# Experts' gate and up projections: one 512-column matmul for two of three 256-column products, summed in pairs afterwards

## The chip, the cores and the metric

The kernel runs on one NeuronCore of a Trainium2 chip. The metric is the device time of one execution in microseconds (us). TensorE multiplies matrices, VectorE (DVE in the rows) and ScalarE (ACT) work on elements, GpSimd (POOL) issues the gathers and scatters, SyncE (SP) issues the weight loads. TensorE appears with two rows: PE for matmuls and PEld for the loading of their stationary operand.

## The reference

The model is one hybrid layer (gated linear attention and RWKV-7), followed by a block with a short convolution and a mixture of 16 experts over 2048 tokens of width 1024. Everything is float32. The change is in the experts:

```python
def expert_choice_ffn(h, w_router, w_gate, w_up, w_down):
    B, N, D = h.shape
    cap = EC_CAPACITY_FACTOR * N // N_EXPERTS
    aff = jax.nn.softmax((h @ w_router).astype(jnp.float32), axis=-1)
    g, idx = lax.top_k(jnp.swapaxes(aff, 1, 2), cap)
    xs = jax.vmap(lambda hb, ib: hb[ib])(h, idx)
    hid = jax.nn.silu(jnp.einsum('becd,edf->becf', xs, w_gate)) * jnp.einsum('becd,edf->becf', xs, w_up)
    ys = jnp.einsum('becf,efd->becd', hid, w_down) * g[..., None].astype(h.dtype)
    return jax.vmap(lambda yb, ib: jnp.zeros((N, D), yb.dtype).at[ib.reshape(-1)].add(yb.reshape(-1, D)))(ys, idx)
```

## The kernel before

The expert loop (`experts`, from L2846) is the last stage of the program. It runs over 16 experts `e`, the first 15 in a hardware loop and the last by itself. Float32 products are made from operands split into a high and a low part of type float32r: for each product, `passes` (L2904 to L2908) issues three matmuls into the same PSUM bank: low weights times high tokens (L2906 in gate/up), high weights times low tokens (L2907), high times high (L2908). The product of the two low parts is left out.

An expert's weights come as 12 chunks of 1 MB (`CH`): chunks 0 to 7 are gate and up in turn, each with 256 of the 1024 hidden columns; chunks 8 to 11 are the down weights. SyncE loads a chunk into one of four raw buffers (`load`, L2883) once the chunk four before it has its low part. ScalarE copies a chunk into one of six high buffers (`split_hi`, L2896, instruction L2898), and VectorE subtracts that from the raw chunk into the low buffer (`split_lo`, L2900, instruction L2902). A chunk is split six chunks ahead of its use, as soon as the matmuls that read its buffer are done.

Gate/up runs over `f`, the eight blocks of 128 hidden columns, and for each over `half` (0 is gate, 1 is up) and over eight blocks `kb` of the model width: 24 matmuls of 256 columns per f and half. Results go to the first 256 columns of bank 2 * (f % 2) + half, so f and f + 2 share banks, and TensorE starts f + 2 only when the hidden tile of f is made. After gate, ScalarE takes SiLU out of the bank (L3069); after up, VectorE multiplies it by the up bank (L3120), which gives the hidden tile; ScalarE makes its high part (L3071), VectorE its low part (L3122). After each odd f, ScalarE and VectorE split two chunks, one after the other, into the buffers of the gate and up chunks of that pair of f.

Then TensorE turns the next expert's gathered tokens (`turn_tokens`, L2910, instruction L2917) into banks 0 to 3, and runs the down stage over f: 12 matmuls of 512 columns each, into banks 4 to 7. Meanwhile ScalarE and VectorE keep the turned tokens as high and low parts (L3057, L3097) and split four more chunks, one after each two f of the down stage. VectorE then copies the gates (L3136) and scales the output (L3143), and GpSimd scatters it.

Which tokens the next expert takes is made in passing: VectorE writes 16 one-hot rows (`mark`, L2818), four ahead of each f from 0 to 3; TensorE multiplies them at f = 4 (L2827), VectorE reduces the list (`keep`, L2833 and L2834), and GpSimd gathers the rows (L2966). All engines run their instructions in the order written; the only coupling is by semaphores.

Of the kernel before, what the change touches and what calls it, by code (L numbers as in the profile page):

```python
# [16 lines left out]
ALU = mybir.AluOpType  # L17
ACT = mybir.ActivationFunctionType
AX = mybir.AxisListType

P = 128
# [2824 lines left out]
def experts(nc, k, wg, wu, wd, aff, idx_all, gate_all, out):  # L2846
# [8 lines left out]
    CH, LOADED, SPLIT, W = 12, 4, 6, KD * 256  # L2855
    F32R = mybir.dt.float32r
    with Phase("ex") as ctx:
        s = semaphores(nc, ctx, ["row", "load0", "load1", "load2", "load3", "hi", "lo", "used", "turned", "x_hi", "x_lo", "gu", "silu",
                                 "hid", "hid_hi", "hid_lo", "y", "ys", "idx", "gates", "consts", "parts", "at", "now", "hot", "listed", "chosen", "gate", "first"])
        gathered = [ctx.enter_context(nc.semaphore(f"gathered{h}")) for h in range(2)]  # L2860
        sent = [ctx.enter_context(nc.semaphore(f"sent{h}")) for h in range(2)]
# [5 lines left out]
        x_hi = sb(nc, ctx, "x_hi", [P, KD, CAP], F32R)  # L2867
        x_lo = sb(nc, ctx, "x_lo", [P, KD, CAP], F32R)
# [35 lines left out]
        def passes(psum, lh, ll, rh, rl, first, last):  # L2904

            nc.tensor.matmul(psum, ll, rh, start=first, stop=False)  # L2906
            nc.tensor.matmul(psum, lh, rl, start=False, stop=False)  # L2907
            return nc.tensor.matmul(psum, lh, rh, start=False, stop=last)  # L2908

        def turn_tokens(pe, kept=None):  # L2910
            for h in range(2):
# [29 lines left out]
        with nc.Block() as block:  # L2941
# [57 lines left out]
            def _(pe):  # L2999
# [8 lines left out]
                def turn(e, last):  # L3008
                    pe.wait_ge(s["x_lo"], e * 4 + 4)
                    for f in range(KD):  # L3010
                        q = f // 2
                        if f == 4 and not last:
                            pe.wait_ge(s["ys"], e * 2 + 1)
                            made.multiply(pe, e + 1)
                        if f >= 2:
                            pe.wait_ge(s["hid"], e * KD + f - 1)
                        for half in range(2):
                            c = 2 * q + half
                            if f % 2 == 0:
                                pe.wait_ge(s["lo"], e * CH + c + 1)  # L3020
                            for kb in range(KD):
                                o = kb * 256 + (f % 2) * P
                                mm = passes(bank[2 * (f % 2) + half][:, 0:CAP], w_hi[c % SPLIT][:, o:o + P], w_lo[c % SPLIT][:, o:o + P],
                                            x_hi[:, kb, :], x_lo[:, kb, :], kb == 0, kb == KD - 1)
                            mm.then_inc(s["gu"], 1)
                    if not last:

                        for h in range(2):
                            pe.wait_ge(gathered[h], e * 16 + 32)
                        turn_tokens(pe, e * KD + KD - 1)  # L3030
                    pe.wait_ge(s["ys"], e * 2 + 1)
                    if not last:
                        pe.wait_ge(s["gate"], e + 2)
                    for both in ((0,), (1,)) if last else ((0, 1),):
                        for f in range(KD):
                            c = 8 + f // 2
                            pe.wait_ge(s["hid_lo"], e * KD + f + 1)
                            if f % 2 == 0:
                                pe.wait_ge(s["lo"], e * CH + c + 1)
                            for h in both:  # L3040
                                hs = slice(h * P, (h + 1) * P)
                                for b in range(2):
# [12 lines left out]
            def _(act):  # L3055
# [10 lines left out]
                def turn(e, last):  # L3066
                    for f in range(KD):
                        act.wait_ge(s["gu"], e * 2 * KD + 2 * f + 1)
                        nc.scalar.activation(sl[:, f % 2, :], bank[2 * (f % 2)][:, 0:CAP], ACT.Silu).then_inc(s["silu"], 1)  # L3069
                        act.wait_ge(s["hid"], e * KD + f + 1)  # L3070
                        nc.scalar.activation(h_hi[:, f, :], hid[:, f % 2, :], ACT.Copy).then_inc(s["hid_hi"], 1)  # L3071
                        if f % 2:
                            for c in (f - 1, f):
                                if last and c + SPLIT >= CH:
                                    continue

                                act.wait_ge(s["gu"], e * 2 * KD + 2 * f + 2)
                                wrap = (e + 1, c + SPLIT - CH) if c + SPLIT >= CH else (e, c + SPLIT)
                                split_hi(act, *wrap)
# [13 lines left out]
            def _(dve):  # L3093
# [14 lines left out]

                def turn(e, last):
                    for f in range(KD):  # L3110
                        if not last and f < 4:
                            if f == 0:
                                made.begin(dve, e + 1)
                            for n in range(4):
                                made.mark(dve, 4 * f + n)
                        if not last and f == 4:
                            made.keep(dve, e + 1)
                        dve.wait_ge(s["gu"], e * 2 * KD + 2 * f + 2)
                        dve.wait_ge(s["silu"], e * KD + f + 1)
                        nc.vector.tensor_tensor(hid[:, f % 2, :], sl[:, f % 2, :], bank[2 * (f % 2) + 1][:, 0:CAP], ALU.mult).then_inc(s["hid"], 1)  # L3120
                        dve.wait_ge(s["hid_hi"], e * KD + f + 1)
                        nc.vector.tensor_tensor(h_lo[:, f, :], hid[:, f % 2, :], h_hi[:, f, :].bitcast(F32), ALU.subtract).then_inc(s["hid_lo"], 1)  # L3122
                        if f % 2:
                            for c in (f - 1, f):
                                if last and c + SPLIT >= CH:
                                    continue
                                wrap = (e + 1, c + SPLIT - CH) if c + SPLIT >= CH else (e, c + SPLIT)
                                split_lo(dve, *wrap)
# [144 lines left out]
```

## Time and profile before

| | us |
|---|---|
| median of 3 runs (lowest, highest) | 3481.72 (3477.43, 3483.88) |
| the profiled execution, its own time | 3478.56 |
| its span, first to last instruction | 3476.8 |
| TensorE busy (share of the span) | 3292.1 (95%) |
| VectorE busy | 2184.4 (63%) |
| ScalarE busy | 1461.6 (42%) |
| one expert in the loop, first gate matmul to the next expert's | 70.5 |

A row of the timeline gives the start of an instruction (or of several merged ones, then with xcount) in us from the start of the span, its duration in us, engine, line and operation, and in brackets how long the engine had been idle and whom it waited for. Matmuls overlap: their duration is longer than the distance of their starts, and it is the distance that counts. PEclk is the clock that TensorE was granted, 1.00 being 2.4 GHz and 0.50 being 1.2 GHz.

### The profile page before, as it was taken

Reading aid. Unit: us, or ns where it says so; the run is one execution under the profiler, and the core shown is the slowest. Engines: PE = TensorE matmul, PEld = TensorE weight load, DVE = VectorE, ACT = ScalarE, POOL = GpSimd, SP = SyncE. Lnnn points to the kernel's source line nnn. Section 1 sums busy time; section 2 is a strip of 40 time slices with the busy share of each in tenths; the row PEclk is TensorE's granted clock in tenths of the full one; section 3 lists DMA queues with packets and bytes.
Section 4 is the critical chain, followed back from the end, with each engine's and each line's share of the span. In section 5 each row is a group of like instructions: output and inputs, shape, how many; then the busy total and the mean of one; then the engine's idle time right before and its main releaser. Section 6 shows DMA issues by size and latency. Waiting matters only on the chain. (4 is left out here: it accounts for less than half of the span.)

```text
span 3476.8 us, 75262 instructions
## 1 busy us (share of the span) xinstructions
PE 3292.1 (95%) x31246; PEld 2819.8 (81%) x31246; DVE 2184.4 (63%) x3703; ACT 1461.6 (42%) x2121; POOL 563.2 (16%) x793
## 2 busy tenths in 40 slices
PE   6999999999699998989999999959999999999998
PEld 5778878788577786867877878749999999999997
DVE  4566766667554555678787866675665656566563
ACT  5445444444154764333232223334444444444442
POOL 3555555545100000000000000000100110010001
PEclk9999999999899999999999999969999999999999
DMA  4222222211133334331213145446666666666663
GB/s 146 57 79 56 66 74 57 84 51 48 54 125 127 123 121 158 128 102 61 73 49 109 61 158 170 146 139 207 207 213 207 207 213 197 215 205 207 216 207 84
DMA packets 361838, 452.83 MB, mean 130 GB/s; under 512 B 15188, under 2 KB 300148, under 8 KB 361588
## 3 DMA queue, kind: packets, MB, share of 16 engines
q1 hardware_dynamic: 350200, 407.33, 36.1%
q0 software_dynamic: 9216, 33.56, 4.2%
q10 hardware_dynamic: 2176, 8.39, 0.6%
q8 instruction: 188, 3.08, 0.4%
q14 instruction: 58, 0.48, 0.0%
HBM read 382.10 MB, written 67.13 MB: 129 GB/s over the span
## 5 line engine op out<-in xcount | busy, mean ns | idle before, releaser
L2906 PE MATMUL bank<-ex_x_hi,ex_w_lo 128*128 128x256 f32 x2048 | 581.4, 284 | 2.0 <-DVE ex_x_lo L3097 2.0
L2907 PE MATMUL bank<-ex_x_lo,ex_w_hi 128*128 128x256 f32 x2048 | 580.2, 283 | 0.0
L2908 PE MATMUL bank<-ex_x_hi,ex_w_hi 128*128 128x256 f32 x2048 | 580.2, 283 | 0.0
L2902 DVE TENSOR_TENSOR ex_w_lo<-ex_w_loaded,ex_w_hi 128x2048 fp32r<-128x2048 f32 x192 | 433.8, 2288 | 226.8 <-ACT ex_w_hi L2898 222.4
L2898 ACT ACTIVATE ex_w_hi<-ex_w_loaded 128x2048 fp32r<-128x2048 f32 x192 | 359.4, 1905 | 171.8 <-PE bank L2908 169.3
L2906 PEld LDWEIGHTS bank<-ex_x_hi,ex_w_lo 128*128 128x128 f32 x2048 | 393.6, 192 | 2.8 <-issue 2.2
L2907 PEld LDWEIGHTS bank<-ex_x_lo,ex_w_hi 128*128 128x128 f32 x2048 | 393.6, 192 | 0.6
L2908 PEld LDWEIGHTS bank<-ex_x_hi,ex_w_hi 128*128 128x128 f32 x2048 | 393.8, 192 | 0.0
L2343 PE MATMUL bank<-sc_tokens_hi,sc_w_lo 128*128 128x512 f32 x672 | 266.4, 396 | 27.5 <-DVE hidden_hT_split L2473 10.8
L2962 POOL CAST ex_idx<-kept_masks 128x2 uint32 (+1 forms) x16 | 3.0, 186 | 1726.6 <-POOLq L79 1415.5
L2345 PE MATMUL bank<-sc_tokens_hi,sc_w_hi 128*128 128x512 f32 x672 | 264.2, 393 | 0.0
L264 PE MATMUL bank<-columns_columns_hi,weights_weights_lo 128*128 128x512 f32 x544 | 226.9, 417 | 9.4 <-DVE columns_columns_lo L849 3.9
L3071 ACT ACTIVATE ex_hid_hi<-ex_hidden 128x256 fp32r<-128x256 f32 x128 | 53.4, 417 | 415.6 <-DVE ex_hidden L3120 415.6
L760 ACT ACTIVATE rw_E<-bank 128x256 f32<-128x256 f32 x160 | 61.0, 381 | 379.3 <-PE bank L371 379.3
L266 PE MATMUL bank<-columns_columns_hi,weights_weights_hi 128*128 128x512 f32 x544 | 214.3, 394 | 0.0
L265 PE MATMUL bank<-columns_columns_lo,weights_weights_hi 128*128 128x512 f32 x544 | 214.1, 394 | 0.0
L2906 PE MATMUL bank<-ex_w_hi,ex_hid_lo 128*128 128x512 f32 x512 | 200.8, 392 | 0.0
L2908 PE MATMUL bank<-ex_w_hi,ex_hid_hi 128*128 128x512 f32 x512 | 199.4, 390 | 0.0
L2907 PE MATMUL bank<-ex_w_lo,ex_hid_hi 128*128 128x512 f32 x512 | 199.2, 389 | 0.0
L1150 POOL TENSOR_TENSOR weights_weights_lo<-plain_weights,weights_weights_hi 128x1024 fp32r<-128x1024 f32 x67 | 164.1, 2450 | 206.5 <-ACT weights_weights_hi L614 206.3
L2343 PEld LDWEIGHTS bank<-sc_tokens_hi,sc_w_lo 128*128 128x128 f32 x672 | 128.1, 191 | 60.1 <-issue 13.5
L3120 DVE TENSOR_TENSOR ex_hidden<-ex_silu,bank 128x256 f32<-128x256 f32 x128 | 53.4, 417 | 157.2 <-PE bank L2908 157.2
(498 smaller groups left out, 8309.2 us busy)
## 6 DMA issues: line engine op xcount, KB each, us to landing
ex_w_loaded<-in_wg SPq DMA_DIRECT2D x64, 1024.0 KB, 5.4
ex_w_loaded<-in_wu SPq DMA_DIRECT2D x64, 1024.0 KB, 6.7
ex_w_loaded<-in_wd SPq DMA_DIRECT2D x64, 1024.0 KB, 5.0
plain_weights<-in_w_in SPq DMA_DIRECT2D x70, 512.0 KB, 4.7
gl_ada_tile<-in_ada_w SPq DMA_DIRECT2D x48, 512.0 KB, 4.4
plain_first_w<-in_sc_w_in SPq DMA_DIRECT2D x24, 1024.0 KB, 5.2
plain_columns<-hT_dram SPq DMA_DIRECT2D x14, 1024.0 KB, 7.5
plain_columns<-in_x SPq DMA_DIRECT2D x16, 512.0 KB, 5.8
```

The source lines that it names most:

```text
L264: nc.tensor.matmul(psum, lo[:, kb, :], h_hi[:, :, at], start=(kb == 0), stop=False)
L265: nc.tensor.matmul(psum, hi[:, kb, :], h_lo[:, :, at], start=False, stop=False)
L266: mm = nc.tensor.matmul(psum, hi[:, kb, :], h_hi[:, :, at], start=False, stop=(kb == KD - 1))
L760: nc.scalar.activation(eb[:], k.psum[:].rearrange("p (i x) -> p i x", x=512)[:, 4:6, 256:384].rearrange("p i (j t) -> p i j t", t=C), ACT. ...
L1150: nc.gpsimd.tensor_tensor(w_lo[n % 3], wraw[n % 3], w_hi[n % 3].bitcast(F32), ALU.subtract).then_inc(s["w_lo"], 1)
L2343: nc.tensor.matmul(psum, w_lo[:, at, kb, :], hi[:, kb, :], start=(kb == 0 and not more), stop=False, skip_group_check=more)
L2345: mm = nc.tensor.matmul(psum, w_hi[:, at, kb, :], hi[:, kb, :], start=False, stop=(kb == H - 1), skip_group_check=more)
L2898: nc.scalar.activation(w_hi[c % SPLIT][:], raw[:, c % LOADED, :], ACT.Copy).then_inc(s["hi"], 1)
L2902: nc.vector.tensor_tensor(w_lo[c % SPLIT][:], raw[:, c % LOADED, :], w_hi[c % SPLIT][:].bitcast(F32), ALU.subtract).then_inc(s["lo"], 1)
L2906: nc.tensor.matmul(psum, ll, rh, start=first, stop=False)
L2907: nc.tensor.matmul(psum, lh, rl, start=False, stop=False)
L2908: return nc.tensor.matmul(psum, lh, rh, start=False, stop=last)
```

## The change

The high and low tokens now lie side by side in one tile `x_parts` [128, 2, 8, 256], and the high weights are multiplied by both at once: one matmul with 512 columns, whose first half is high weights times low tokens and whose second half is high times high. Low weights times high tokens is a second matmul of 256 columns, added to the first half. A bank so holds two results, and VectorE adds them in pairs by one reduction (`add_part`), which reads column t and column 256 + t of the bank and writes one float32 column to SBUF. SiLU now reads and writes SBUF; the multiply reads both operands from SBUF.

Three more things move. The chunk split that follows the gate chunk of an odd f is now issued right after that f's gate matmuls, between the gate sum and the up sum on VectorE and ahead of SiLU on ScalarE; the other stays behind the f. The 16 one-hot rows are written in two groups of eight ahead of f = 0 and f = 2. The next expert's tokens are turned after f = 0 of the down stage instead of ahead of it.

```diff
+        x_parts = sb(nc, ctx, "x_parts", [P, 2, KD, CAP], F32R)
+        x_lo, x_hi = x_parts[:, 0], x_parts[:, 1]
...
+        def split_ahead(engine, split, e, c):
+            split(engine, e + (c + SPLIT) // CH, (c + SPLIT) % CH)
+        def both_parts(psum, wh, wl, kb):
+            nc.tensor.matmul(psum, wh, x_parts[:, :, kb, :], start=(kb == 0), stop=False)
+            return nc.tensor.matmul(psum[:, 0:CAP], wl, x_hi[:, kb, :], start=False, stop=(kb == KD - 1))
+        def add_part(dst, b):
+            return nc.vector.tensor_reduce(dst, bank[b][:].rearrange("p (n t) -> p t n", n=2), AX.X, ALU.add)
...
-                                mm = passes(bank[2 * (f % 2) + half][:, 0:CAP], w_hi[c % SPLIT][:, o:o + P], w_lo[c % SPLIT][:, o:o + P],
-                                            x_hi[:, kb, :], x_lo[:, kb, :], kb == 0, kb == KD - 1)
+                                mm = both_parts(bank[2 * (f % 2) + half][:], w_hi[c % SPLIT][:, o:o + P], w_lo[c % SPLIT][:, o:o + P], kb)
...
+                            if f == 0 and not last:
+                                for h in range(2):
+                                    pe.wait_ge(gathered[h], e * 16 + 32)
+                                turn_tokens(pe, e * KD + KD - 1)
...
                         act.wait_ge(s["gu"], e * 2 * KD + 2 * f + 1)
-                        nc.scalar.activation(sl[:, f % 2, :], bank[2 * (f % 2)][:, 0:CAP], ACT.Silu).then_inc(s["silu"], 1)
+                        if f % 2 and not (last and f - 1 + SPLIT >= CH):
+                            split_ahead(act, split_hi, e, f - 1)
+                        act.wait_ge(s["gate_sum"], e * KD + f + 1)
+                        nc.scalar.activation(sl[:, f % 2, :], sl[:, f % 2, :], ACT.Silu).then_inc(s["silu"], 1)
                         act.wait_ge(s["hid"], e * KD + f + 1)
                         nc.scalar.activation(h_hi[:, f, :], hid[:, f % 2, :], ACT.Copy).then_inc(s["hid_hi"], 1)
-                        if f % 2:
-                            for c in (f - 1, f):
...
+                        if f % 2 and not (last and f + SPLIT >= CH):
+                            act.wait_ge(s["gu"], e * 2 * KD + 2 * f + 2)
+                            split_ahead(act, split_hi, e, f)
...
-                        if not last and f < 4:
+                        if not last and f in (0, 2):
                             if f == 0:
                                 made.begin(dve, e + 1)
-                            for n in range(4):
+                            for n in range(8):
                                 made.mark(dve, 4 * f + n)
...
+                        dve.wait_ge(s["gu"], e * 2 * KD + 2 * f + 1)
+                        add_part(sl[:, f % 2, :], 2 * (f % 2)).then_inc(s["gate_sum"], 1)
+                        if f % 2 and not (last and f - 1 + SPLIT >= CH):
+                            split_ahead(dve, split_lo, e, f - 1)
                         dve.wait_ge(s["gu"], e * 2 * KD + 2 * f + 2)
+                        add_part(hid[:, f % 2, :], 2 * (f % 2) + 1).then_inc(s["up_sum"], 1)
+                        dve.wait_ge(s["up_sum"], e * KD + f + 1)
                         dve.wait_ge(s["silu"], e * KD + f + 1)
-                        nc.vector.tensor_tensor(hid[:, f % 2, :], sl[:, f % 2, :], bank[2 * (f % 2) + 1][:, 0:CAP], ALU.mult).then_inc(s["hid"], 1)
+                        nc.vector.tensor_tensor(hid[:, f % 2, :], sl[:, f % 2, :], hid[:, f % 2, :], ALU.mult).then_inc(s["hid"], 1)
                         dve.wait_ge(s["hid_hi"], e * KD + f + 1)
                         nc.vector.tensor_tensor(h_lo[:, f, :], hid[:, f % 2, :], h_hi[:, f, :].bitcast(F32), ALU.subtract).then_inc(s["hid_lo"], 1)
-                        if f % 2:
-                            for c in (f - 1, f):
...
+                        if f % 2 and not (last and f + SPLIT >= CH):
+                            split_ahead(dve, split_lo, e, f)
```

## Rows read from the trace of the kernel before

**Rows 1.** Busy time of one expert: window, its length, PE, PEld, DVE, ACT, POOL, PEclk.
```profile
2689.30:2759.80 70.50, 70.50 (x529) 66.67 (x528) 42.21 (x57) 31.15 (x33) 6.13 (x8) 1.00 0.67 208
```
**Rows 2.** Chain of waits (start, us, engine, line): token transposes of two successive experts.
```profile
3018.46 1.75 PE bank L2917 x16
...
3088.98 1.75 PE bank L2917 x16
```
**Rows 3.** Timeline of TensorE: gate/up matmuls (23 starts), then down matmuls (43 starts).
```profile
2729.77 0.28 PE L2906 MATMUL bank<-ex_x_hi,ex_w_lo 128*128 128x256 f32 x1
...
2732.41 0.28 PE L2907 MATMUL bank<-ex_x_lo,ex_w_hi 128*128 128x256 f32 x1
...
2738.23 0.39 PE L2907 MATMUL bank<-ex_w_lo,ex_hid_hi 128*128 128x512 f32 x1
...
2747.79 0.39 PE L2907 MATMUL bank<-ex_w_lo,ex_hid_hi 128*128 128x512 f32 x1
```
**Rows 4.** Timeline of VectorE in one expert, from the end of the previous down stage.
```profile
2694.02 2.73 DVE L3143 SCALAR_TENSOR_TENSOR ex_y<-bank,ex_gates,ex_g_row 128x512 f32<-128x512 f32 x4 [0.21 <-DVE ex_gates L3136]
...
2696.96 0.87 DVE L2818 TENSOR_SCALAR ex_one_hot<-ex_one_to,ex_place_now 128x256 bf16<-128x256 bf16 x4
2697.75 0.41 DVE L3120 TENSOR_TENSOR ex_hidden<-ex_silu,bank 128x256 f32<-128x256 f32 x1
2698.65 0.42 DVE L3122 TENSOR_TENSOR ex_hid_lo<-ex_hidden,ex_hid_hi 128x256 fp32r<-128x256 f32 x1 [0.48 <-ACT ex_hid_hi L3071]
...
2701.09 0.42 DVE L3120 TENSOR_TENSOR ex_hidden<-ex_silu,bank 128x256 f32<-128x256 f32 x1 [1.23 <-PE bank L2908]
...
2703.80 4.49 DVE L2902 TENSOR_TENSOR ex_w_lo<-ex_w_loaded,ex_w_hi 128x2048 fp32r<-128x2048 f32 x2 [1.38 <-ACT ex_w_hi L2898]
2708.21 0.87 DVE L2818 TENSOR_SCALAR ex_one_hot<-ex_one_to,ex_place_now 128x256 bf16<-128x256 bf16 x4
...
2719.73 0.15 DVE L2833 TENSOR_REDUCE kept_masks<-bank 128x4 f32 x1
...
2719.87 0.41 DVE L3120 TENSOR_TENSOR ex_hidden<-ex_silu,bank 128x256 f32<-128x256 f32 x1
```
**Rows 5.** Timeline of ScalarE, the same expert.
```profile
2689.49 1.92 ACT L2898 ACTIVATE ex_w_hi<-ex_w_loaded 128x2048 fp32r<-128x2048 f32 x1 [3.44 <-PE bank L2908]
...
2701.54 0.42 ACT L3071 ACTIVATE ex_hid_hi<-ex_hidden 128x256 fp32r<-128x256 f32 x1 [2.65 <-DVE ex_hidden L3120]
2701.87 1.90 ACT L2898 ACTIVATE ex_w_hi<-ex_w_loaded 128x2048 fp32r<-128x2048 f32 x1
```
**Rows 6.** Groups by shape on VectorE: shapes, count | busy us, mean ns | idle before.
```profile
L3097 DVE TENSOR_TENSOR ex_x_lo<-bank,ex_x_hi 128x512 fp32r<-128x512 f32 x64 | 39.6, 680 | 0.6 <-ACT ex_x_hi L3057 0.6
...
L936 DVE TENSOR_REDUCE rw_group_stat<-rw_Y 128x8 f32<-128x512 f32 x16 | 10.9, 678 | 0.0
...
L2833 DVE TENSOR_REDUCE kept_masks<-bank 128x4 f32 x15 | 2.3, 155 | 0.0
```
**Rows 7.** TensorE pauses (timeline), then windows behind three of them with PEclk.
```profile
1664.26 0.47 PE L2343 MATMUL bank<-sc_tokens_hi,sc_w_lo 128*128 128x512 f32 x1 [1.41 <-DVE sc_part L2492]
...
1605.45 0.47 PE L2343 MATMUL bank<-sc_tokens_hi,sc_w_lo 128*128 128x512 f32 x1 [1.91 <-DVE sc_part L2492]
...
1147.89 0.53 PE L1335 MATMUL bank<-weights_weights_hi,columns_columns_lo 128*128 128x256 f32 x1 [2.34 <-DVE columns_columns_lo L1692]
...
2055.08 0.47 PE L2028 MATMUL bank<-hidden_hT_split,hidden_first_w_split 128*128 128x512 f32 x1 [2.92 <-PEq L79]
...
1147.90:1151.30 3.40, 3.40 (x16) 3.40 (x17) 3.40 (x4) 3.40 (x5) 0.00 (x0) 0.50 1.16 328
1605.50:1608.90 3.40, 3.40 (x15) 2.81 (x16) 3.23 (x6) 1.33 (x3) 0.00 (x0) 1.00 0.00 0
2055.10:2058.50 3.40, 3.40 (x10) 2.68 (x11) 3.36 (x3) 0.00 (x0) 0.00 (x0) 0.61 0.94 298
```
**Rows 8.** Timeline of VectorE ahead of the loop: an operation that reads every fifth element.
```profile
2283.59 0.44 DVE L2684 TENSOR_TENSOR ch_gate_rest<-kept_masks,ex_token_parts 128x256 f32<-128x256 f32 x1
```

More of the change, by code:

```diff
@@ L2857, in experts @@
     with Phase("ex") as ctx:
-        s = semaphores(nc, ctx, ["row", "load0", "load1", "load2", "load3", "hi", "lo", "used", "turned", "x_hi", "x_lo", "gu", "silu",
+        s = semaphores(nc, ctx, ["row", "load0", "load1", "load2", "load3", "hi", "lo", "used", "turned", "x_hi", "x_lo", "gu", "gate_sum", "up_sum", "silu",
                                  "hid", "hid_hi", "hid_lo", "y", "ys", "idx", "gates", "consts", "parts", "at", "now", "hot", "listed", "chosen", "gate", "first"])
@@ L2866, in experts @@
         xg = sb(nc, ctx, "x_gathered", [P, 2, D])
-        x_hi = sb(nc, ctx, "x_hi", [P, KD, CAP], F32R)
-        x_lo = sb(nc, ctx, "x_lo", [P, KD, CAP], F32R)
+        x_parts = sb(nc, ctx, "x_parts", [P, 2, KD, CAP], F32R)
+        x_lo, x_hi = x_parts[:, 0], x_parts[:, 1]
         h_hi = sb(nc, ctx, "hid_hi", [P, KD, CAP], F32R)
@@ L3022, in turn @@
                                 o = kb * 256 + (f % 2) * P
-                                mm = passes(bank[2 * (f % 2) + half][:, 0:CAP], w_hi[c % SPLIT][:, o:o + P], w_lo[c % SPLIT][:, o:o + P],
-                                            x_hi[:, kb, :], x_lo[:, kb, :], kb == 0, kb == KD - 1)
+                                mm = both_parts(bank[2 * (f % 2) + half][:], w_hi[c % SPLIT][:, o:o + P], w_lo[c % SPLIT][:, o:o + P], kb)
                             mm.then_inc(s["gu"], 1)
[L3026 to L3030, printed above, removed]
                     pe.wait_ge(s["ys"], e * 2 + 1)
@@ L3068, in turn @@
                         act.wait_ge(s["gu"], e * 2 * KD + 2 * f + 1)
-                        nc.scalar.activation(sl[:, f % 2, :], bank[2 * (f % 2)][:, 0:CAP], ACT.Silu).then_inc(s["silu"], 1)
+                        if f % 2 and not (last and f - 1 + SPLIT >= CH):
+                            split_ahead(act, split_hi, e, f - 1)
+                        act.wait_ge(s["gate_sum"], e * KD + f + 1)
+                        nc.scalar.activation(sl[:, f % 2, :], sl[:, f % 2, :], ACT.Silu).then_inc(s["silu"], 1)
                         act.wait_ge(s["hid"], e * KD + f + 1)
                         nc.scalar.activation(h_hi[:, f, :], hid[:, f % 2, :], ACT.Copy).then_inc(s["hid_hi"], 1)
-                        if f % 2:
-                            for c in (f - 1, f):
[L3074 to L3079, printed above, removed]
+                        if f % 2 and not (last and f + SPLIT >= CH):
+                            act.wait_ge(s["gu"], e * 2 * KD + 2 * f + 2)
+                            split_ahead(act, split_hi, e, f)
                     if not last:
@@ L3117, in turn @@
                             made.keep(dve, e + 1)
+                        dve.wait_ge(s["gu"], e * 2 * KD + 2 * f + 1)
+                        add_part(sl[:, f % 2, :], 2 * (f % 2)).then_inc(s["gate_sum"], 1)
+                        if f % 2 and not (last and f - 1 + SPLIT >= CH):
+                            split_ahead(dve, split_lo, e, f - 1)
                         dve.wait_ge(s["gu"], e * 2 * KD + 2 * f + 2)
+                        add_part(hid[:, f % 2, :], 2 * (f % 2) + 1).then_inc(s["up_sum"], 1)
+                        dve.wait_ge(s["up_sum"], e * KD + f + 1)
                         dve.wait_ge(s["silu"], e * KD + f + 1)
-                        nc.vector.tensor_tensor(hid[:, f % 2, :], sl[:, f % 2, :], bank[2 * (f % 2) + 1][:, 0:CAP], ALU.mult).then_inc(s["hid"], 1)
+                        nc.vector.tensor_tensor(hid[:, f % 2, :], sl[:, f % 2, :], hid[:, f % 2, :], ALU.mult).then_inc(s["hid"], 1)
                         dve.wait_ge(s["hid_hi"], e * KD + f + 1)
                         nc.vector.tensor_tensor(h_lo[:, f, :], hid[:, f % 2, :], h_hi[:, f, :].bitcast(F32), ALU.subtract).then_inc(s["hid_lo"], 1)
-                        if f % 2:
-                            for c in (f - 1, f):
[L3125 to L3128, printed above, removed]
+                        if f % 2 and not (last and f + SPLIT >= CH):
+                            split_ahead(dve, split_lo, e, f)
                     if not last:
```

## Prediction

> **What bounds the kernel now.** I first read the busy time of one expert, from 2689.3 to 2759.8: TensorE 70.5 of 70.5 us at clock 1.00, VectorE 42.2, ScalarE 31.2 [rows 1]. The chain of waits says the same: in the expert loop it is TensorE alone, and the same matmul comes back every 70.52 us, 3018.46 to 3088.98 [rows 2]. Then I read TensorE's timeline. Gate/up matmuls of 256 columns start 0.120 us apart (22 intervals in 2.64 us), down matmuls of 512 columns 0.2276 us apart (42 intervals in 9.56 us) [rows 3]. One expert is 384 x 0.120 = 46.08, 96 x 0.2276 = 21.85, 1.75 for the 16 token transposes [rows 2], and the remaining 0.84 for the 32 small matmuls of the choice. There is no gap: VectorE and ScalarE are late nowhere. What has to be read next is how much room they have, and that is in their timelines [rows 4, 5], not in their busy shares.
>
> **The change on TensorE.** Per (f, half, kb) three matmuls, 3 x 0.120 = 0.360, become one of 512 and one of 256 columns: 0.2276 + 0.120 = 0.3476 [rows 3]. There are 128 such triples in an expert: 1.59 us saved, 25 us in 16 experts. That is the most that TensorE can give: 68.9 us per expert. The weight load that goes is hidden behind matmuls anyway.
>
> **The change on VectorE and ScalarE.** Each f now needs two sums over a 128x512 bank. No row shows a reduction from PSUM of 512 elements to 256. Nearest rows: a reduction of 512 elements in SBUF to 8 takes 0.678, an operation on 512 elements of a bank 0.680, a reduction of a few elements 0.155 [rows 6]. I take 0.68, and 0.60 until the next independent instruction starts (the low parts that start at 2703.80 take 4.49, and the next instruction starts 4.41 after them: 0.08 overlaps [rows 4]). Lower bound: the price of 256 elements, 0.41 (the multiply at 2697.75) [rows 4]; a gain is excluded, since the sums are extra work. Upper bound: half rate, the part that goes with the elements doubled: 0.155 + 2 x 0.525 = 1.20. The multiply then waits for the second sum and for SiLU. A dependent start costs between 0.03 (ScalarE's split of 2701.87 takes 1.90, its low part starts at 2703.80; 0.04 where I need it alone) and 0.21 (the scaling after the gate copy, which waits for more than one semaphore) [rows 4, 5]; I take 0.12. SiLU now reads SBUF (about 0.42, as the copy of the hidden tile) and runs beside the second sum or a weight split; margin about 0.2 us.
>
> These engines hand work to each other in a fixed order, so I place the durations one after another, in starts on VectorE:
> - Even f: gate sum, +0.60 up sum, +0.68 + 0.12 multiply: 1.40 from the gate sum to the multiply.
> - Multiply of an even f to that of the next f: ScalarE copies the hidden tile and then splits the gate weights of the following f; in the old rows a split's low part starts 2.71 after the multiply (2701.09 to 2703.80). The odd f's gate sum lies in that wait. The low part takes 4.41/2 = 2.205 (2703.80 to 2708.21), then up sum 0.68 + 0.12: 5.72.
> - Multiply of the odd f to the next gate sum: again 2.71, and 2.205: 4.92.
>
> A pair of f takes 1.40 + 5.72 + 4.92 = 12.04 us [rows 4, 5]. TensorE's pair would take 32 x 0.3476 = 11.12, and took 11.52 before. Formerly a pair had one such round trip, both splits being back to back after the odd f, and VectorE then sat waiting for TensorE. Now each pair has two round trips and four sums, three of them on the path: moving the gate weights' split before the up sum starts it earlier when VectorE is ahead, but puts it on the path when VectorE is behind. It is behind from the start: after the last down matmul it still splits a weight chunk, scales the output and writes the one-hot rows, 8.26 us until the first multiply (2689.49 to 2697.75), plus 0.79 for four more marks, which are now all eight ahead of f = 0: 9.05 [rows 4, 5].
>
> One expert by this path: 9.05, four pairs 48.16, eight marks at f = 2 1.58, the list's reduction at f = 4 0.14 (2719.73 to 2719.87) give 58.93; the last multiply starts 4.92 before that and ends 0.41 later: 54.42. TensorE can then turn the second token half (its bank needs that multiply; it moved behind f = 0 of the down stage): 0.04 + 0.88. Seven eighths of the down stage follow, 84 x 0.2276 = 19.12, and 0.21 until ScalarE starts the next split. Sum 74.7 us against 70.5: +4.15. TensorE's saving is spent in waiting: it waits for the freed banks in gate/up and for the last transposes. For 15 experts 62; the last one has neither marks, next tokens nor the late splits, so there TensorE's -1.6 shows: **+60.6 us**.
>
> Two consequences. The moved transposes cost nothing by themselves and their cover is f = 0 of the down stage, 2.73 us; without cover they would wait as long as the multiply is late, and that is what happens. From f = 7's matmuls to the end of the first transposes TensorE needs 5.56 + 2.73 + 0.88 = 9.17, while the multiplies of f = 5 and 7, which gate the two ends, are 12.04 apart: a pause of about 2.7 us in each expert. Gather, loads: the list's reduction comes about 35 us into the expert, the gather needs some 10 us more and its tokens are wanted at 51; GpSimd's queue holds only that. SP's loads wait for VectorE's low parts as before, each a pair ahead of its use. Both stay hidden.
>
> **The clock.** Between 1000 and 2100 us the trace has six TensorE pauses of 1.41 to 1.91 us, after which the granted clock stayed 1.00 (that is 2.4 GHz), and four of 2.34 to 2.92 us, after which it stood at half (1.2 GHz): 0.50 to 0.61 over the next 3.4 us [rows 7]. A pause of 2.7 us is among the latter. At 0.50 to 0.61 for 3.4 us, 1.3 to 1.7 us of work is lost, in the stretch that is on the path. I take 1.5, 15 times: **+22 us**.
>
> The profiled execution took 3478.6 us (span 3476.8), 3.2 below the median of the runs. 3478.6 + 60.6 + 22 = **3561 us**, 2.3% slower.
>
> **A rule of the Trainium skill against the sums.** Rows: a VectorE operation that reads every fifth 2-byte element of SBUF takes 0.44, one without it 0.41 [rows 4, 8]; so a stride as such costs little there. No row here reads a bank in steps of one element. The Trainium skill (Advanced Engine Details and Errata, PSUM Cachelines) says "Every two consecutive elements should be contiguous for best throughput"; the sums read pairs 256 columns apart. It gives no price for VectorE; by it the sums could come out like the third rival below.
>
> **The rivals.**
> 1. The path is as above, but the clock stays up after the pause (the transposes on both sides may keep it up): 3478.6 + 60.6 = 3539. For it: the six pauses up to 1.91. Chance 0.22.
> 2. Faster: a sum is so short that VectorE keeps up and TensorE's saving shows. Three sums per pair, 12 per expert, lie on the path, and 4.15 us has to go, 0.35 from each: it decides at 0.33 per sum instead of 0.68. Below that the time goes towards 3478.6 - 25 = 3454. Against it: 256 elements from a bank already take 0.41. That the waits cost 0.04 instead of 0.12 would move the point to 0.39. Chance 0.07, and 0.04 for a time within 0.2% of before (which is about what a measurement of this kernel can tell from no change).
> 3. The strided sums run at half rate, 1.20: 0.52 more, 12 times per expert, 6.2 us x 15 = 94: 3655. Chance 0.12.
> 4. The change doesn't do what it says, in that a 512-column matmul over two separate 256-column runs streams slower: it would be hidden, since TensorE waits anyway by 74.7 - 68.9 us per expert. It alters none of the times.
>
> **How the numbers follow.** Forecast 0.55, rivals 0.22, 0.07, 0.12, and 0.04 unchanged. Its own bounds: sums at 0.60, dependent starts at 0.04 and no half clock (4.15 - 0.64 - 12 x 0.08 = 2.55 per expert) give about +37, so 3515; dependent starts at 0.21 (8 x 0.09 x 15 = 11 more), sums at 0.75 (12 x 0.07 x 15 = 13 more) and a full 1.7 us of lost clock give 3590. Range 3515 to 3600; outside are the rivals 2 and 3 and no change. Faster 0.07, within 0.2% 0.04, slower 0.89.
>
> **What would show it.** In the trace after: gate sums of about 0.68; TensorE waiting for the hidden multiply (in gate/up and before the second half of the transposes), an expert period near 75 to 76 instead of 70.5; VectorE with no wait for TensorE after f = 0; low parts of the two splits of a pair no longer back to back but about 5.7 apart; clock rows of half after each pause. The forecast is wrong if the period is 69 with VectorE waiting for TensorE, or if the sums differ from 0.68 by 0.2 or more.

## The result and the profile after

| | us |
|---|---|
| kernel before, runs beside it: median | 3480.9 (3477.43 to 3483.88) |
| kernel after: median (lowest, highest) | 3552.66 (3547.87, 3555.0) |
| ratio after to before, 95% interval | 1.0205 [1.0187, 1.0222] |
| after, the profiled execution, its own time (span) | 3547.87 (3545.8) |

The change makes the kernel 2% slower; the prediction was 3561, with a range of 3515 to 3600.

First the busy time of two successive experts after the change, from the second half of the token transposes to that of the next expert. Columns: window, its length, busy time of PE, PEld, DVE, ACT, POOL with instructions, granted clock, DMA share, GB/s.

```profile
2692.40:2768.20 75.80, 71.71 (x400) 61.04 (x400) 52.80 (x73) 31.54 (x33) 6.11 (x8) 0.98 0.62 194
2768.20:2842.40 74.20, 70.29 (x400) 59.74 (x400) 52.69 (x73) 31.45 (x33) 6.11 (x8) 1.00 0.63 198
```

An expert took 70.50 us with TensorE busy throughout [rows 1]. Now it takes 74.2 or 75.8, TensorE stands idle for some 4 us of it, and VectorE has 52.7 us of work instead of 42.21. The period is the distance from one expert to the next, taken here between the starts of the gate copy on VectorE (one per expert). Before it is 70.51 throughout; after, the 14 distances in the hardware loop are 74.2 seven times and 75.8 seven times, in turn but for one place. The fourteen take 1049.95 us together instead of 987.19: +62.8. The first expert adds 4.6 and the last takes 0.6 off. The stages ahead of the loop, which the change doesn't touch, ran 2.2 us longer in this profile. Together +69.0, the difference of the two spans.

Whom TensorE waits for, from the waits between 2400 and 3400 us (total us, times, longest):

```profile
PE bank L2930 <- DVE ex_hidden L3136: 28.2, 13, 2.4
PE bank L2916 <- DVE ex_hidden L3136: 20.6, 24, 1.1
```

Both are waits for the multiply that makes the hidden tile. L2916 is the wide matmul, which waits at f = 4 and f = 6 for a freed bank; L2930 are the token transposes, of which the second half waits. The kernel before had neither wait. VectorE's own waits in the same stretch:

```profile
DVE ex_w_lo L2902 <- ACT ex_w_hi L2898: 242.6, 154, 3.2
DVE ex_hid_lo L3138 <- ACT ex_hid_hi L3086: 50.4, 104, 0.5
DVE ex_y L3155 <- DVE ex_gates L3148: 2.9, 14, 0.2
```

TensorE isn't among them. But for 0.2 us per expert behind its own gate copy, VectorE waits for ScalarE alone: these two engines, in turns, now set the pace of gate/up. That is also why VectorE can be busy for no more than 53 of 75 us and still be what all wait for.

The same in VectorE's timeline, the stretch that answers to [rows 4]: the one-hot rows, f = 0, f = 1, the marks of f = 2, and the gate sums of f = 4 and f = 6.

```profile
2721.73 1.86 DVE L2818 TENSOR_SCALAR ex_one_hot<-ex_one_to,ex_place_now 128x256 bf16<-128x256 bf16 x8
2723.45 0.68 DVE L2921 TENSOR_REDUCE ex_silu<-bank 128x256 f32<-128x512 f32 x1
2724.05 0.68 DVE L2921 TENSOR_REDUCE ex_hidden<-bank 128x256 f32<-128x512 f32 x1
2724.76 0.42 DVE L3136 TENSOR_TENSOR ex_hidden<-ex_silu,ex_hidden 128x256 f32<-128x256 f32 x1
2725.67 0.43 DVE L3138 TENSOR_TENSOR ex_hid_lo<-ex_hidden,ex_hid_hi 128x256 fp32r<-128x256 f32 x1 [0.48 <-ACT ex_hid_hi L3086]
2726.01 0.68 DVE L2921 TENSOR_REDUCE ex_silu<-bank 128x256 f32<-128x512 f32 x1
2727.48 2.29 DVE L2902 TENSOR_TENSOR ex_w_lo<-ex_w_loaded,ex_w_hi 128x2048 fp32r<-128x2048 f32 x1 [0.78 <-ACT ex_w_hi L2898]
2729.69 0.68 DVE L2921 TENSOR_REDUCE ex_hidden<-bank 128x256 f32<-128x512 f32 x1
2730.41 0.43 DVE L3136 TENSOR_TENSOR ex_hidden<-ex_silu,ex_hidden 128x256 f32<-128x256 f32 x1
2731.32 0.42 DVE L3138 TENSOR_TENSOR ex_hid_lo<-ex_hidden,ex_hid_hi 128x256 fp32r<-128x256 f32 x1 [0.49 <-ACT ex_hid_hi L3086]
2733.12 2.29 DVE L2902 TENSOR_TENSOR ex_w_lo<-ex_w_loaded,ex_w_hi 128x2048 fp32r<-128x2048 f32 x1 [1.38 <-ACT ex_w_hi L2898]
2735.33 1.66 DVE L2818 TENSOR_SCALAR ex_one_hot<-ex_one_to,ex_place_now 128x256 bf16<-128x256 bf16 x8
2736.91 0.68 DVE L2921 TENSOR_REDUCE ex_silu<-bank 128x256 f32<-128x512 f32 x1
...
2748.93 0.68 DVE L2921 TENSOR_REDUCE ex_silu<-bank 128x256 f32<-128x512 f32 x1
...
2760.81 0.68 DVE L2921 TENSOR_REDUCE ex_silu<-bank 128x256 f32<-128x512 f32 x1
```

A pair of f takes 11.88 us (2748.93 to 2760.81): 1.31 from the even gate sum to its multiply (2723.45 to 2724.76), 5.65 to the odd f's multiply (2730.41), 4.92 to the next gate sum (to 2735.33, where the marks come in between). The low parts of the two splits of a pair no longer follow each other: they start 5.64 apart (2727.48, 2733.12), each after its own wait for ScalarE. Each time VectorE hands a hidden tile to ScalarE and stands until ScalarE has copied it and made the high part of a chunk; that is one round trip, and a pair of f now has two. The odd f's gate sum at 2726.01 lies ahead of such a wait.

ScalarE over f = 0 and f = 1 (answers to [rows 5]):

```profile
2714.26 1.92 ACT L2898 ACTIVATE ex_w_hi<-ex_w_loaded 128x2048 fp32r<-128x2048 f32 x1 [3.44 <-PE bank L2908]
...
2724.16 0.42 ACT L3084 ACTIVATE ex_silu<-ex_silu 128x256 f32<-128x256 f32 x1 [5.75 <-DVE ex_silu L2921]
2725.22 0.42 ACT L3086 ACTIVATE ex_hid_hi<-ex_hidden 128x256 fp32r<-128x256 f32 x1 [0.64 <-DVE ex_hidden L3136]
2725.54 1.90 ACT L2898 ACTIVATE ex_w_hi<-ex_w_loaded 128x2048 fp32r<-128x2048 f32 x1
```

SiLU ends at 2724.58, the up sum at 2724.73: SiLU is hidden with 0.15 to spare. The split behind it can't start before the copy of the hidden tile, and that waits for the multiply.

The sums themselves, grouped by shape (busy us, mean ns, idle before), answer to [rows 6]:

```profile
L2921 DVE TENSOR_REDUCE ex_silu<-bank 128x256 f32<-128x512 f32 x128 | 87.4, 683 | 0.0
L2921 DVE TENSOR_REDUCE ex_hidden<-bank 128x256 f32<-128x512 f32 x128 | 87.2, 681 | 0.0
```

Last the pause ahead of the second half of the transposes in four successive experts on TensorE's timeline, with the clock over the 3.4 us from there (answers to [rows 7]):

```profile
2692.39 1.80 PE L2930 MATMUL bank<-kept_masks,ex_x_gathered 128*128 128x128 f32 x8 [2.24 <-DVE ex_hidden L3136]
...
2768.24 1.09 PE L2930 MATMUL bank<-kept_masks,ex_x_gathered 128*128 128x128 f32 x8 [2.35 <-DVE ex_hidden L3136]
...
2842.43 1.66 PE L2930 MATMUL bank<-kept_masks,ex_x_gathered 128*128 128x128 f32 x8 [2.27 <-DVE ex_hidden L3136]
...
2918.27 1.09 PE L2930 MATMUL bank<-kept_masks,ex_x_gathered 128*128 128x128 f32 x8 [2.28 <-DVE ex_hidden L3136]
```

```profile
2692.40:2695.80 3.40, 3.40 (x13) 3.01 (x14) 1.60 (x2) 3.40 (x5) 0.00 (x0) 0.53 0.93 303
2768.20:2771.60 3.40, 3.35 (x19) 2.94 (x20) 1.55 (x2) 3.38 (x5) 0.00 (x0) 1.00 0.92 301
2842.40:2845.80 3.40, 3.37 (x13) 2.99 (x14) 1.57 (x2) 3.39 (x5) 0.00 (x0) 0.56 0.86 299
2918.30:2921.70 3.40, 3.40 (x19) 2.97 (x20) 1.62 (x2) 3.40 (x5) 0.00 (x0) 1.00 0.90 299
```

The eight transposes take 1.09 us at full clock and 1.66 or 1.80 where the clock stood at half, and in 3.4 us 13 matmuls start instead of 19. But for one place in the loop, every second of these pauses is followed by half clock. An expert that is 75.8 long is one that has such a stretch at its transposes. Half clock also comes twice in gate/up, from 2440.0 and from 3115.9, behind pauses of 1.08 and 1.15 us at f = 4, and there it costs nothing: TensorE then waits less ahead of the transposes, 1.47 and 1.49 us, and these two experts stay at 74.2. The later of the two, with the clock from there:

```profile
3114.47 0.49 PE L2916 MATMUL bank<-ex_x_parts,ex_w_hi 128*128 128x512 f32 x1 [1.15 <-DVE ex_hidden L3136]
...
3143.95 1.09 PE L2930 MATMUL bank<-kept_masks,ex_x_gathered 128*128 128x128 f32 x8 [1.49 <-DVE ex_hidden L3136]
```

```profile
3115.90:3119.30 3.40, 3.40 (x13) 2.91 (x12) 2.67 (x2) 1.00 (x2) 0.00 (x0) 0.50 0.00 0
```

### The profile page after: what moved, and what is told of

The parts are those of the page before. It is cut to its first block and busy times, and to the rows that moved or that the text cites. A ratio compares the mean times of both kernels' runs of the same rounds, so it can differ in the third digit from the quotient of the medians.

```text
span 3545.8 us, 71667 instructions
## 1 busy us (share of the span) xinstructions
PE 3304.1 (93%) x29198; PEld 2723.3 (77%) x29198; DVE 2353.6 (66%) x3959; ACT 1467.6 (41%) x2121; POOL 563.7 (16%) x793
## 5 line engine op out<-in xcount | busy, mean ns | idle before, releaser
L2916 PE MATMUL bank<-ex_x_parts,ex_w_hi 128*128 128x512 f32 x2048 | 730.4, 401 | 25.8 <-DVE ex_hidden L3136 23.8
L2917 PE MATMUL bank<-ex_x_parts,ex_w_lo 128*128 128x256 f32 x2048 | 576.4, 281 | 0.0
L2916 PEld LDWEIGHTS bank<-ex_x_parts,ex_w_hi 128*128 128x128 f32 x2048 | 386.7, 189 | 125.5 <-issue 31.3
L2917 PEld LDWEIGHTS bank<-ex_x_parts,ex_w_lo 128*128 128x128 f32 x2048 | 388.9, 190 | 0.6
L3084 ACT ACTIVATE ex_silu<-ex_silu 128x256 f32<-128x256 f32 x128 | 52.2, 408 | 259.5 <-DVE ex_silu L2921 256.5
L2344 PE MATMUL bank<-hidden_hT_split,sc_w_hi 128*128 128x512 f32 x384 | 150.1, 391 | 0.0
L2345 PEld LDWEIGHTS bank<-sc_tokens_hi,sc_w_hi 128*128 128x128 f32 x672 | 127.4, 190 | 26.5
```

The lines of the kernel that those rows point to most:

```text
L2345: mm = nc.tensor.matmul(psum, w_hi[:, at, kb, :], hi[:, kb, :], start=False, stop=(kb == H - 1), skip_group_check=more)
L2916: nc.tensor.matmul(psum, wh, x_parts[:, :, kb, :], start=(kb == 0), stop=False)
L2917: return nc.tensor.matmul(psum[:, 0:CAP], wl, x_hi[:, kb, :], start=False, stop=(kb == KD - 1))
```

## The experiments

Theory (T): VectorE and ScalarE, in turns, need 11.9 us for a pair of f, more than TensorE's 11.1 or 11.2; they start behind and stay behind, and TensorE waits for the multiply. It takes the sums and the moved split together. Rivals: the sums alone; the moved split alone; the moved transposes; the wide matmul itself being slower than its columns.

**1. The sums away.** SiLU and the multiply read the second half of the bank directly. The two products with a low part are made but not used.

```diff
-                        add_part(sl[:, f % 2, :], 2 * (f % 2)).then_inc(s["gate_sum"], 1)
...
-                        nc.scalar.activation(sl[:, f % 2, :], sl[:, f % 2, :], ACT.Silu).then_inc(s["silu"], 1)
+                        nc.scalar.activation(sl[:, f % 2, :], bank[2 * (f % 2)][:, CAP:2 * CAP], ACT.Silu).then_inc(s["silu"], 1)
```

> The changed kernel without its 256 sums: SiLU and the multiply read the second half of each bank (high weights times high tokens), so the products with low parts are left out of the hidden tile. TensorE's work, the moved splits, marks and transposes are those of the changed kernel. Theory (the sums and the round trips between VectorE and ScalarE set the period): without the sums VectorE keeps up, TensorE bounds again, 68.9 us per expert, about 3481 - 25 = 3456 us. Rival (the wide matmul streams slower from its two runs of 256 columns, or the moved pieces cost by themselves): 3500 us or more, with wide matmuls more than 0.228 us apart or pauses on TensorE.

Measured: 3463.99 us, ratio to before 0.9947 [0.9931, 0.9962]. Busy time of one expert:

```profile
2690.00:2759.26 69.26, 69.26 (x402) 59.55 (x401) 42.45 (x58) 31.16 (x33) 7.99 (x8) 1.00 0.68 212
```

Without the sums TensorE is busy throughout again, at full clock, with the moved split and the moved transposes still there. So neither of these two makes TensorE wait by itself in this order. It also gives TensorE's own time in this order: 69.26 an expert and not 68.9, 0.36 more, which over 16 experts is some 6 of the 8 us that the run took longer than expected. In this expert a wide and a narrow matmul together take 0.3507 us (126 distances of wide matmuls) instead of 0.3476. That is a mean of two paces. The first and the last of 61 wide matmuls at f = 0 to 3, and of 61 at f = 4 to 7:

```profile
2692.52 0.40 PE L2916 MATMUL bank<-ex_x_parts,ex_w_hi 128*128 128x512 f32 x1
...
2713.72 0.40 PE L2916 MATMUL bank<-ex_x_parts,ex_w_hi 128*128 128x512 f32 x1
...
2715.68 0.39 PE L2916 MATMUL bank<-ex_x_parts,ex_w_hi 128*128 128x512 f32 x1
...
2736.48 0.39 PE L2916 MATMUL bank<-ex_x_parts,ex_w_hi 128*128 128x512 f32 x1
```

That is 21.20 / 60 = 0.3533 us, and behind the choice at f = 4 it is 20.80 / 60 = 0.3467, less than 0.3476. All 14 experts of this run have the slow pace in the first half and the fast one in the second. At the fast pace throughout, an expert would take some 68.8 us (an estimate: 69.26 - 64 x 0.0066), the 68.9 of the prediction.

**2. The sums kept, both splits back behind the odd f.** This undoes one part of the change.

```diff
-                        if f % 2 and not (last and f - 1 + SPLIT >= CH):
-                            split_ahead(dve, split_lo, e, f - 1)
...
-                        if f % 2 and not (last and f + SPLIT >= CH):
-                            split_ahead(dve, split_lo, e, f)
+                        if f % 2:
+                            for c in (f - 1, f):
+                                if not (last and c + SPLIT >= CH):
+                                    split_ahead(dve, split_lo, e, c)
```

(on ScalarE in the same way)

> The changed kernel with all sums, but both weight splits of a pair back to back behind its odd f, as in the kernel before. Theory: a pair of f then has one round trip; on VectorE 0.60 + 0.71 to the multiply, 1.24 to the odd gate sum, 1.31 to its multiply, 2.71 and 4.41 for the two low parts: 10.98 us, under TensorE's 11.12. VectorE catches up, TensorE's saving shows: about 69.5 us per expert (0.4 to 0.5 left for the late one-hot rows), no half clock, 3466 us, 0.4% faster than before. Rival (the four sums are too much for VectorE wherever the splits stand): 3530 us or more.

Measured: 3469.93 us, ratio 0.9966 [0.9954, 0.9978]: faster than before, and 2.3% faster than after. Period 69.72 to 70.09. VectorE's multiplies of f = 0 and f = 1 and the low parts behind them, then the gate sums of f = 4 and f = 6:

```profile
2705.70 0.43 DVE L3134 TENSOR_TENSOR ex_hidden<-ex_silu,ex_hidden 128x256 f32<-128x256 f32 x1
...
2708.27 0.42 DVE L3134 TENSOR_TENSOR ex_hidden<-ex_silu,ex_hidden 128x256 f32<-128x256 f32 x1
...
2710.98 4.49 DVE L2902 TENSOR_TENSOR ex_w_lo<-ex_w_loaded,ex_w_hi 128x2048 fp32r<-128x2048 f32 x2 [1.38 <-ACT ex_w_hi L2898]
...
2728.11 0.68 DVE L2921 TENSOR_REDUCE ex_silu<-bank 128x256 f32<-128x512 f32 x1
...
2739.12 0.68 DVE L2921 TENSOR_REDUCE ex_silu<-bank 128x256 f32<-128x512 f32 x1
```

The odd multiply comes 2.57 after the even one (2705.70 to 2708.27) instead of 5.65, the two low parts are one block again, and the pair takes 11.01 (2728.11 to 2739.12). That is under TensorE's 32 x 0.3507 = 11.22, so what VectorE is behind at f = 0 shrinks from pair to pair instead of growing. One short pause is left, at f = 4:

```profile
PE bank L2916 <- DVE ex_hidden L3134: 4.0, 14, 0.4
```

With 1 this settles the cause: with one round trip per pair the sums cost 0.5 us an expert (69.8 against 69.26), and in the order of 1 the moved split costs nothing without the sums. Together they make a pair 11.88 long.

**3. The tokens turned after f = 1 of the down stage.**

```diff
-                            if f == 0 and not last:
+                            if f == 1 and not last:
```

> The changed kernel with the next tokens turned after f = 1 of the down stage instead of after f = 0. Theory: the late multiply of f = 7 is covered by 2.73 us more of matmuls, the pause of 2.3 us goes, so does the half clock behind it: every expert about 71.5 us instead of 74.2 and 75.8 in turn, 3500 us. Rival (the half clock comes from something else in the loop, or the period is VectorE's alone and TensorE only waits elsewhere): experts of two kinds remain, 3530 us or more.

Measured: 3495.62 us, ratio 1.0042 [1.0027, 1.0057]; period 71.51 to 71.69. The pause ahead of the transposes and the half clock are gone, those of gate/up are not:

```profile
PE bank L2916 <- DVE ex_hidden L3136: 22.9, 28, 1.1
```

That row over 1000 us, or 14 experts, is 1.64 per expert, and 69.26 + 1.64 = 70.9; some 0.7 of the 71.6 is not in the waits that the view lists. Twice the cover (5.5 instead of 2.73 us) is more than the multiply is late. So the pause at the transposes, with what the clock adds, is worth 75.0 - 71.6 = 3.4 us an expert, the larger part of the loss.

**4. The one-hot rows in four groups of four again.**

```diff
-                        if not last and f in (0, 2):
+                        if not last and f < 4:
...
-                            for n in range(8):
+                            for n in range(4):
```

> The changed kernel with the one-hot rows written four ahead of each f from 0 to 3, as before, instead of eight ahead of f = 0 and 2. Theory: the four ahead of f = 1 and 3 fall into VectorE's wait for ScalarE's split (0.78 us of idle time there), so 0.8 comes off the path twice: about 72.5 us per expert, the pause ahead of the transposes shrinks to under 1 us, the clock stays up, about 3515 us. Rival (VectorE's busy time sets the period): no change, 3550 us.

Measured: 3514.69 us, ratio 1.0092 [1.0077, 1.0108]; period 72.53 to 72.95. Less work ahead of f = 0 makes VectorE less late there, and the pause ahead of the transposes falls to 1.33; it comes in 6 of 14 experts. A new wait shows up at the choice, since the last four marks now end later, and behind it something unexpected. Two of these pauses, then the clock of the 3.4 us from there:

```profile
2660.43 1.18 PE L2827 MATMUL bank<-ex_parts_now,ex_one_hot 128*128 128x5 bf16 x20 [1.04 <-DVE ex_one_hot L2818]
...
2733.38 1.17 PE L2827 MATMUL bank<-ex_parts_now,ex_one_hot 128*128 128x5 bf16 x20 [1.05 <-DVE ex_one_hot L2818]
```

```profile
2660.45:2663.85 3.40, 3.35 (x27) 2.81 (x28) 3.40 (x6) 1.49 (x2) 0.00 (x0) 0.65 0.21 87
2733.40:2736.80 3.40, 3.35 (x33) 2.81 (x34) 3.40 (x6) 1.49 (x2) 0.00 (x0) 1.00 0.22 88
```

A pause of 1.04 is followed by half clock, one of 1.05 isn't; it follows in 8 of 14 experts. Where it does, TensorE is slower up to the transposes and has no pause there, so that such an expert is at most 0.4 us longer than the others, not 1.6. Behind both pauses stand the 32 small matmuls of the choice; whether those matter was not tried.

**5 and 6. One sum more, off the path and on it.** A sum that nobody uses is made ahead of the gate sum of each odd f (5) or of each even f (6). By T the odd f's gate sum lies in VectorE's wait for ScalarE; the even f's is on the path.

```diff
+                        if f % 2 == 1:
+                            add_part(spare[:], 2 * (f % 2)).then_inc(s["again"], 1)
                         add_part(sl[:, f % 2, :], 2 * (f % 2)).then_inc(s["gate_sum"], 1)
```

> The changed kernel with the gate sum of each odd f done twice (the first into a spare tile), 4 x 0.60 = 2.4 us more of VectorE per expert. Theory (only what lies on the round trips counts): the extra sum falls into the 0.78 us in which VectorE waits for ScalarE's split, so nothing changes: 3553 us, within 4 us. Rival (VectorE's busy time sets the period): 2.4 us per expert, about 3589 us.

Measured: 3549.4 us, ratio 1.02 [1.0183, 1.0217], as the kernel after. Two gate sums of even f, 11.89 apart with the spare sum in between:

```profile
2741.89 0.68 DVE L2922 TENSOR_REDUCE ex_silu<-bank 128x256 f32<-128x512 f32 x1
...
2744.46 0.68 DVE L2922 TENSOR_REDUCE ex_spare<-bank 128x256 f32<-128x512 f32 x1
...
2753.78 0.68 DVE L2922 TENSOR_REDUCE ex_silu<-bank 128x256 f32<-128x512 f32 x1
```

> The same, with the gate sum of each even f done twice. Theory: that sum lies on the path, 0.60 x 4 = 2.4 us per expert, about 36 us; the pause ahead of the transposes grows from 2.3 to about 2.9 us, so the clock may fall in every expert instead of every second, up to 11 us more: 3589 to 3600 us. Rival (busy time): 3589 us, the same as for the odd f.

Measured: 3591.77 us, ratio 1.032 [1.0303, 1.0337]; periods 76.4 (4 of 14) and 78.0 (10 of 14), which is 2.2 longer than after, and with half clock at the transposes in ten experts instead of seven. The same instruction, the same count: nothing in one place, 39 us in the other (3591.77 - 3552.66). Against experiment 5, which has ten such experts as well, the period is 2.37 us longer on average (77.54 against 75.17), which is the four sums of 0.60. This is the strongest evidence for T, since the busy time of VectorE is the same in both, 2391 to 2392 us.

**7. The kernel before with the split moved, and nothing else.** Three narrow matmuls, no sums, transposes ahead of the down stage.

> The kernel before, with no sums and its old matmuls, and with one part of the change alone: the split behind an odd f's gate matmuls is taken ahead of SiLU (ScalarE) and of the multiply (VectorE), the other split stays behind the f. Theory (two round trips per pair are the cost, the sums fill them up): VectorE and ScalarE now need two round trips per pair even without sums, so some pauses of TensorE must appear in an expert that had none; placing the durations one after another gives a period of 71.5 us instead of 70.5, so about 3495. Rival (the sums alone are the cost, the moved split is free): 3480, no pauses in the loop.

Measured: 3496.78 us, ratio 1.005 [1.0034, 1.0066]; period 71.73. One pause per expert:

```profile
2744.62 1.09 PE L2921 MATMUL bank<-kept_masks,ex_x_gathered 128*128 128x128 f32 x8 [1.00 <-DVE ex_hidden L3123]
```

(L2921 is the transpose in this kernel.) The moved split makes the multiply of f = 7 late by itself, and TensorE meets it at the transposes, which have no cover there. In 1 they lie behind f = 0 of the down stage, and there is no pause (the marks and the matmuls differ there too). The moved split is a loss of 1.2 us an expert if done alone.

**8. One run of 512 columns.** As 2, with low and high tokens of one kb next to each other.

```diff
-        x_parts = sb(nc, ctx, "x_parts", [P, 2, KD, CAP], F32R)
-        x_lo, x_hi = x_parts[:, 0], x_parts[:, 1]
+        x_parts = sb(nc, ctx, "x_parts", [P, KD, 2, CAP], F32R)
+        x_lo, x_hi = x_parts[:, :, 0], x_parts[:, :, 1]
...
-            nc.tensor.matmul(psum, wh, x_parts[:, :, kb, :], start=(kb == 0), stop=False)
+            nc.tensor.matmul(psum, wh, x_parts[:, kb], start=(kb == 0), stop=False)
```

> As e2_splits_behind, but low and high tokens of one kb lie next to each other, so that the wide matmul reads one run of 512 columns instead of two of 256. In e2 and e1 a wide and a narrow matmul start 0.3506 us apart (126 intervals), not 0.3476 as the down and gate/up rows of before gave. If the two runs are the reason, the spacing becomes 0.3476, an expert 128 x 0.003 = 0.4 us shorter, 6 us in all: 3464. If the reason is the mixture of a wide and a narrow matmul, the spacing and the time stay those of e2: 3470.

Measured: 3471.26 us, ratio 0.9977 [0.9968, 0.9986]: no better than 2. The distance of wide matmuls, averaged over each of 14 experts, lies between 0.350 and 0.355 in both, and both have stretches at 0.3533 and at 0.3467, as in 1. So the two runs are not the reason for the slower spacing. In 1, 2, 8 and 9 the pace changes only at the start of an f, and f = 0 and 1 have the slow one in every expert; what chooses it stays open.

**9. As 8, with the marks ahead of f = 1 and 3 and the list at f = 5.**

```diff
-                        if f == 4 and not last:
+                        if f == 5 and not last:
...
-                        if not last and f in (0, 2):
-                            if f == 0:
+                        if not last and f in (1, 3):
+                            if f == 1:
```

> As e8_one_run, and the one-hot rows are written ahead of f = 1 and 3 and the list is made at f = 5, so that VectorE is not held ahead of f = 0 and f = 2. Theory (VectorE's order is what TensorE waits for): the pauses of e2 at f = 4 (0.41 us, in some experts) go, the period falls by about 0.3 us against e8, 4 us in all: 3460 with one run paying, 3466 without. Rival (e2 is at the floor of TensorE already): no difference from e8.

Measured: 3467.79 us, ratio 0.9969 [0.9957, 0.9981]. TensorE has no wait left in the loop, but the period falls only to 69.59 to 69.84 and the gain over 8 is within the intervals: the slow pace of 0.3533 holds from f = 0 to 4 in every expert and at f = 6 and 7 in 9 of 14, more than in experiment 1. Without a wait, what is left is TensorE's own time at these paces; experiments 2, 8 and 9 are one result, some 0.3% below before.

## Why the prediction was right

**The path.** The sum of the prediction for one expert can be read off the rows above. From ScalarE's first split after the down stage to the first gate sum 9.19 (2714.26 to 2723.45; predicted 9.05); four pairs of 11.88 (predicted 12.04), the last without its closing 4.92; marks 1.58 and list 0.14 as predicted. The last multiply then ends at 53.9 (predicted 54.42) and the rest of the way is 0.04 + 0.88 + 19.12 + 0.21 as predicted: 74.2 against 74.7. The first stretch is 0.14 longer and the four pairs 0.64 shorter. The 0.64 is the dependent start, which a pair has twice. The prediction took 0.12 between 0.03 and 0.21; from the up sum to the multiply the rows show 0.03 (2724.05 + 0.68 to 2724.76). The nearest row for it was the lower one, a start that waits for one engine; it was set too high in the middle of its bounds. Over 15 experts the 0.5 is 7 us.

**The sums.** Predicted 0.68, and 0.60 to the next independent start; measured 0.681 and 0.683 over 256 instructions, and 0.60 (2723.45 to 2724.05). The third rival, half rate, is out. The Trainium skill (Advanced Engine Details and Errata, PSUM Cachelines) wants two consecutive elements to be contiguous for best throughput; here the pairs lie 256 columns apart and the sum takes no longer than a contiguous pass over 512 elements of a bank, 0.680 [rows 6]. For this sum the trace shows no penalty, and the measurement decides.

**What is late, and where it shows.** The lag meets TensorE at f = 4, f = 6 (1.1 and 0.5 to 0.6 us) and at the second half of the transposes (2.23 to 2.43, and the two of 1.47 and 1.49). The prediction said 2.7 there; its own terms, 12.04 - 9.17, give 2.87. The pair is 0.16 shorter, and the view counts from the end of the last transpose, not from its start. Removing any of the things that feed the lag removes part of it: sums (1), split (2), cover (3), marks (4).

**The clock.** This is the term that was mis-sized. Half clock was to follow each pause, at 1.5 us: 22 us. It follows every second one, at 75.8 - 74.2 = 1.6: seven times, 11 us, and about 1 in the first expert. The price was right, the count wrong. The rows of before showed pauses up to 1.91 without and from 2.34 with half clock [rows 7]; the pauses here are at the edge between them. But the length isn't what decides, which was the prediction's step from the rows to "after each pause": 2.24 at 2692.39 has half clock behind it and 2.35 at 2768.24 has none. Never half clock, the first rival, gave 3539 and is off to the other side.

**The sum.** Clock 10 less and path 7 less than predicted, the last expert 1 less gained and 2.2 us of drift in stages the change doesn't touch: 3561 - 14 = 3547, and the profiled execution took 3547.87.

**The other rivals.** Faster needed a sum of 0.33; it is 0.68. Yet experiment 2 shows a way to the faster side that the rivals didn't contain: not shorter sums, but one round trip fewer. Even there not all of the 25 us of TensorE's saving is to be had: some 18 is what experiment 1 gives without any sum, and 9 to 13 what experiments 2, 8 and 9 show. The fourth rival (the wide matmul streams slower because of its two runs) is out by experiment 8. A slower spacing exists, 0.003 per pair of matmuls in the mean of experiment 1, with one run as with two; in the kernel after it lies under TensorE's waits.

Hidden, as predicted: SiLU, the gathers and the weight loads. No wait for a DMA is among TensorE's or VectorE's waits above.

## What to carry to other kernels

When a bound engine is relieved by giving work to two others, count the round trips between those two per unit of work, not their busy time: here 53 of 75 us busy set the pace. An added instruction is free where its engine waits anyway, so keep the waits together in one block and put the new work into it, instead of cutting the block in two with a second wait. Before moving work to shorten one engine's path, measure the same instruction at two places in the order, once off and once on the suspected path; the pair of runs tells more than any sum.

## What the runs showed of the hardware

- Nearly equal pauses of TensorE in equal surroundings are followed by half clock (1.2 GHz) in some experts only: with 2.23 to 2.44 us in every second expert of after and in two of three experts of experiment 5 (periods 75.6, 75.6, 74.0), and behind pauses of 1.04 in 8 of 14 experts of experiment 4, which is less than the 1.41 and 1.91 of before that left the clock at 1.00 [rows 7]. In a stage that the change doesn't touch, a pause of 2.51 was followed by 0.58 in before (from 1800.40) and the same pause, 2.54, by 1.00 in after (from 1802.50). Something besides the length of the pause decides; no run here tells what.
- Half clock costs time only where TensorE is on the path: 1.6 us an expert behind the transposes of after, nothing in its gate/up, at most 0.4 in experiment 4.
- A wide matmul of 512 columns followed by one of 256 takes 0.3533 us in some stretches and 0.3467 in others, at full clock, where matmuls of one width give 0.2276 + 0.120 = 0.3476 [rows 3]. In experiments 1, 2, 8 and 9 a pace is kept over whole blocks of f (60 distances above). One contiguous run or two makes no difference; what chooses the pace is not known.
- A reduction over pairs that lie 256 columns apart in a bank costs VectorE the same as a contiguous pass, 0.68 us for 512 elements in 128 partitions.
